# Banded attention in token order, with the output projection between its steps

## The chip, the cores and the metric

The kernel runs on all 8 cores of one Trainium2 chip. Each core computes one of the eight batch elements, with the same program and no exchange between the cores. The time is the device time of the slowest core in microseconds (us).

## The reference, cut to what matters

One encoder layer on 2048 tokens of width 1024. Two groups of eight heads of size 64 read one normalised input; group A attends to all tokens, group B to a band of 128 tokens on either side, with a learned sink and a position bias. Each group's output is multiplied by a gate. The two halves together go through one output projection, an RMS norm and a residual add.

```python
oa = global_attention(qa, ka, va) * jax.nn.silu(ga)
ob = window_attention(qb, kb, vb, rel_table, sink_b[l]) * jax.nn.silu(gb)
y = jnp.concatenate([oa, ob], axis=-1) @ w_out[l]
x = x + gate[:, None, :] * rms_norm(y, g_post[l])

# window_attention, for blocks n of 128 queries and their 3 blocks of keys
s = jnp.einsum('bnqkgd,bnskd->bnkgqs', qb, kb) * scale + bias
s = jnp.where(valid[None, :, None, None], s, MASK_VALUE)
e = jnp.exp(s - m)
p = e / (jnp.sum(e, axis=-1, keepdims=True) + jnp.exp(sk - m))
o = jnp.einsum('bnkgqs,bnskd->bnqkgd', p.astype(v.dtype), vb)
```

## The kernel before, in words

The program is written as one list of operations per engine. The helper `Prog` derives semaphore waits from declared reads and writes; each engine works through its list in the order in which the operations were added, and waits in front of an operation hold up all that follow on that engine. A read of a PSUM bank counts as a write there: two users of one bank follow each other in program order.

The stages follow one another: input norm and modulation, input projections, global attention (lines 749 to 838), banded attention (from line 847), output projection. The stages up to the end of global attention are not touched, apart from the layout of one table.

**Banded attention.** A group `g` is a pair of query blocks (256 tokens) and one of two key heads (four query heads each): sixteen groups, all pairs for the first key head and then all for the second. A group has three steps `c`, one for each of the key blocks before, at and after the queries; that makes 48 steps. Step `i`:

- `b_qk` (881, 884): scores in PSUM, by pairs of half-height matmuls of 256 columns, two pairs for the two query blocks. Steps alternate between banks 0/1 and 2/3. It is issued two steps ahead.
- `b_exp` (894): one exponential by ScalarE of 128x1024 from PSUM to one of two f32 buffers `etmpB` in SBUF. Then two multiplies (899) by the table `ET` (exponential of the bias, zero outside the band), 128x512 each, into bf16 tiles `PTB`; in two of three steps one of them runs on GpSimd (`pool`), the rest on VectorE.
- `b_pv` (916 to 938): a one-row matmul that adds the sink to the sums, then for each key block value matmuls and matmuls with ones, which make the sums. Half of the first query block's are issued in the group's second step, the rest in the third. Two pairs of banks (4/5, 6/7) alternate.
- `b_post` (946 to 956) of the group before, at the end of the third step: logarithms of the sums in two halves and one exponential of the negative on ScalarE, which gives the reciprocal; three products on VectorE, with the gate and with the two halves of the output, written over the gate in `GT`.

**Output projection.** `p5_block` handles 128 tokens: sixteen matmuls of 512 columns (981) into one of two bank pairs; square with running sum (985), logarithm and exponential of one column (988, 990) on ScalarE; scaling from PSUM (993) and residual add (997) on VectorE; store and the load of `x` three blocks ahead on SP's queue. All sixteen blocks come after the last group. The loop:

```python
for i in range(nB):
    b_exp(i)
    ...
    elif i + 2 < nB:
        b_qk(i + 2)
    if itersB[i][1] == 1:
        b_pv(itersB[i][0], 0)
    if itersB[i][1] == 2:
        b_pv(itersB[i][0], 1)
        if itersB[i][0] >= 1:
            gprev = itersB[i][0] - 1
            b_post(gprev)
```

Of the kernel before, what the change touches and what calls it, by code (L numbers as in the profile page):

```python
# [6 lines left out]
F32 = mybir.dt.float32  # L7
# [207 lines left out]
def build_program(stop=None):  # L215
# [29 lines left out]
    with contextlib.ExitStack() as stack:  # L245
# [81 lines left out]
        ET = f32v(o_ET, 3072).rearrange("p (h c q) -> p h c q", h=8, c=3)  # L327
# [108 lines left out]
        def btab_compute(h):  # L436
# [3 lines left out]
            for c in range(3):  # L440
                a_c = 257 - 128 * c
                P.add("dve", lambda e, c=c, a_c=a_c: e.tensor_copy(out=ET[:, h, c, :], in_=bank(pb)[:, a_c:a_c + 128]),
                      reads=[("ps", pb)], writes=[("ET", h)])

# [122 lines left out]
        if stop == 1:  # L567
# [8 lines left out]
            dump("ET", ET, [128, 8, 3, 128], F32)  # L576
# [273 lines left out]
        o_B = o_hT + 2560  # L850
        etmpB = [f32v(o_B + i * 1024, 1024).rearrange("p (u c) -> p u c", u=2) for i in range(2)]
        PTB = [bf16v(o_B + 2048 + i * 512, 512).rearrange("p (u c) -> p u c", u=2) for i in range(6)]
        RtB = Rt
        TtB = Tt

# [3 lines left out]
        def bsl(ap, blk):  # L859
            return ap[:, blk * 256:(blk + 1) * 256]  # L860

        groupsB = ([(kv, np_) for np_ in range(NT // 2) for kv in range(2)] if KNOBS.get("overlap5", False)
                   else [(kv, np_) for kv in range(2) for np_ in range(NT // 2)])
        itersB = [(g, c) for g in range(len(groupsB)) for c in range(3)]

        def b_valid(n, c):
            return 0 <= n - 1 + c < NT

        def b_qk(i):
            g, c = itersB[i]  # L870
            kv, np_ = groupsB[g]
            sL, sU = (0, 1) if (i % 2 == 0 or KNOBS.get("overlap5", False)) else (2, 3)
            for blk in range(2):
                n = 2 * np_ + blk
                if not b_valid(n, c):
                    continue
# [4 lines left out]
                P.add("pe", lambda e, blk=blk, ksl=ksl, nsl=nsl: e.matmul(bsl(bank(sL), blk), KB[0:64, kv, ksl],  # L881
                                                                          QB[0:64, 2 * kv:2 * kv + 2, nsl], start=True, stop=True),
                      reads=rd, writes=[("ps", sL)])
                P.add("pe", lambda e, blk=blk, ksl=ksl, nsl=nsl: e.matmul(bsl(bank(sU), blk), KB[64:128, kv, ksl],
                                                                          QB[64:128, 2 * kv:2 * kv + 2, nsl], start=True, stop=True),
                      reads=rd, writes=[("ps", sU)])

        def b_exp(i):
            g, c = itersB[i]
            kv, np_ = groupsB[g]  # L890
            sL, sU = (0, 1) if (i % 2 == 0 or KNOBS.get("overlap5", False)) else (2, 3)
            ei = i % 2
            slot = (g % 2) * 3 + c
            P.add("act", lambda e: e.activation(out=etmpB[ei], in_=psum[:, sL:sL + 2, :], func=AF.Exp, scale=0.125),  # L894
                  reads=[("ps", sL), ("ps", sU)], writes=[("etmpB", ei)])
            for u in range(2):
                et_ap = ET[:, 4 * kv:4 * kv + 4, c, :].rearrange("p (hh u) q -> p u hh q", u=2)[:, u, :, :].unsqueeze(1).broadcast_to([128, 2, 2, 128])
                eng = KNOBS.get("b_mul_eng", "pool") if (u == 0 and c != 2) else "dve"
                P.add(eng, lambda e, u=u, et_ap=et_ap: e.tensor_tensor(out=v4(PTB[slot][:, u, :]), in0=v4(etmpB[ei][:, u, :]), in1=et_ap, op=ALU.mult),  # L899
                      reads=[("etmpB", ei)] + [("ET", 4 * kv + j) for j in range(4)], writes=[("PTB", slot, u)])  # L900

        def b_pv(g, part):
            kv, np_ = groupsB[g]
            OB1, OB2 = (4, 5) if g % 2 == 0 else (6, 7)
# [196 lines left out]
```

How the kernel before makes its waits and increments, by code:

```python
    def emit(self, eng_name, eng, final_waits=()):  # L154
        waited = {}
        for op in self.ops[eng_name]:
            for d, kinds in op.deps.items():
                if not self._needs_wait(d, kinds, eng_name):
                    continue
                if d.kind == "dma":
                    sem, val = d.sem, d.sem_val
                else:
                    sem, val = self.eng_sem[d.eng], d.inc_val
                if waited.get(sem.num, 0) >= val:
                    continue
                eng.wait_ge(sem, val)
                waited[sem.num] = val
            ins = op.fn(eng)
            if op.kind == "dma":
                ins.then_inc(op.sem, 16)
            elif op.inc_needed:
                ins.then_inc(self.eng_sem[eng_name], 1)
        for sem, val in final_waits:
            eng.wait_ge(sem, val)
```

## Time and profile before

| | |
|---|---|
| Runs | 726.16, 722.1, 758.9 us; median 726.16 |
| Profiled execution: span of its slowest core | 719.8 us |
| Spans of the eight cores | 712.0 to 719.8 us |
| TensorE matmuls busy | 573.9 us (80%) |
| VectorE busy | 424.4 us (59%) |
| ScalarE busy | 474.2 us (66%) |
| GpSimd busy | 68.3 us (9%) |
| Mean granted TensorE clock, core 0 | 0.902 |

The span is the time from the first to the last instruction of the slowest core in one profiled execution. No other time of that execution is given, so the span stands for its own time; the runs are other executions, timed as a whole. Busy shares are averages over stages that differ much. The granted clock is a share of 2.4 GHz: 1.00 is that level and 0.50 is 1.2 GHz; values between are means of the two over time.

### The profile page before, as it was taken

The page shows a single profiled execution, that of the slowest core. Times are in us where ns is not written, and L with a number is a line of the kernel's source. Part 1 is how long each engine was busy: PE and PEld are TensorE (multiplying, and loading weights), DVE is VectorE, ACT ScalarE, POOL GpSimd, SP SyncE. Part 2 cuts the span into 40 slices and gives each one's busy share as a digit, 9 for nine tenths or more (in the row PEclk, how much of TensorE's full clock was granted, in tenths as well). Part 3 has the DMA queues.
Part 4 walks back from the last instruction along what each step waited for, and adds up shares of the span by engine and source line. Part 5 has one row for each costly group of instructions (what it writes and reads, how often), then busy time and mean ns, then how long its engine had stood idle before and what let it go on. Part 6 is the DMA issues. An engine that isn't in the chain of part 4 may idle for free.

```text
span 719.8 us, 13079 instructions; the slowest of 8 cores (712.0 to 719.8 us)
## 1 busy us (share of the span) xinstructions
PE 573.9 (80%) x3504; PEld 226.7 (31%) x3504; DVE 424.4 (59%) x534; ACT 474.2 (66%) x734; POOL 68.3 (9%) x60
## 2 busy tenths in 40 slices
PE   0223467887999988699999999999975877777995
PEld 0223123333444444122222222222222333332442
DVE  1223725545675556345566546664568999993775
ACT  3540237255314688899999999999974766762443
POOL 3000200000000000000000000000012344340000
PEclk9999989789999999799999999999995555657998
DMA  8999982122321300450000000000000000000886
GB/s 177 242 245 169 158 88 27 26 27 26 38 30 15 30 1 2 70 136 1 1 1 1 2 1 1 2 2 1 1 1 1 2 1 2 1 0 26 295 296 232
DMA packets 33342, 42.88 MB, mean 60 GB/s; under 512 B 16324, under 2 KB 25796, under 8 KB 33270
## 3 DMA queue, kind: packets, MB, share of 16 engines
q0 software_dynamic: 24064, 13.93, 15.7%
q1 hardware_dynamic: 9206, 28.12, 12.2%
q8 instruction: 30, 0.49, 0.3%
q14 instruction: 42, 0.34, 0.2%
HBM read 47.56 MB, written 8.40 MB: 78 GB/s over the span
## 4 chain that ended last, share of the span: by engine, by line
PE 68%; DMA 11%; DVE 11%; ACT 4%; issue 3%; another core or an unknown queue 1%; POOL 0%; DVEq 0%; ACTq 0%; POOLq 0%
PE psum L773 12%; PE psum L605 12%; PE psum L791 12%; PE psum L981 8%; PE psum L795 8%; DMA big<-w_ada 7%; DVE big L899 7%; PE psum L636 6%; DMA big<-w_in 4%; PE psum L929 3%; PE psum L935 2%; PE psum L438 1%; ACT big L614 1%; ACT big L612 1%
## 5 line engine op out<-in xcount | busy, mean ns | idle before, releaser
L781 ACT ACTIVATE big<-psum 128x1024 bf16<-128x1024 f32 x256 | 235.2, 1154 | 1.1 <-PE psum L775 1.0
L816 DVE RECIPROCAL big<-psum 64x512 f32<-64x512 f32 x16 | 53.6, 3350 | 101.1 <-PE psum L797 101.1
L605 PE MATMUL psum<-big 128*128 128x512 bf16 x448 | 101.5, 385 | 5.6 <-DMA big<-w_in 5.6
L791 PE MATMUL psum<-big 128*64 128x512 bf16 x256 | 103.8, 405 | 0.3 <-ACT big L781 0.3
L793 PE MATMUL psum<-big 128*64 128x512 bf16 x256 | 103.8, 406 | 0.0
L775 PE MATMUL psum<-big 64*128 64x512 bf16 x256 | 99.9, 391 | 0.0
L773 PE MATMUL psum<-big 64*128 64x512 bf16 x256 | 96.4, 377 | 2.4 <-ACT big L781 2.4
L797 PE MATMUL psum<-big 128*64 128x512 bf16 x256 | 97.5, 381 | 0.0
L795 PE MATMUL psum<-big 128*64 128x512 bf16 x256 | 97.5, 381 | 0.0
L899 POOL TENSOR_TENSOR big<-big 128x512 bf16<-128x512 f32 x32 | 46.5, 1474 | 301.3 <-ACT big L894 252.1
L894 ACT ACTIVATE big<-psum 128x1024 f32<-128x1024 f32 x48 | 47.4, 1022 | 38.2 <-DVE big L899 31.3
L899 DVE TENSOR_TENSOR big<-big 128x512 bf16<-128x512 f32 x64 | 63.4, 1046 | 2.5 <-ACT big L894 1.7
L636 PE MATMUL psum<-big 128*128 128x512 bf16 (+1 forms) x256 | 57.7, 385 | 8.1 <-DVE big L582 8.1
L605 PEld LDWEIGHTS psum<-big 128*128 128x128 bf16 x448 | 44.2, 99 | 58.7 <-issue 8.9
L981 PE MATMUL psum<-big 128*128 128x512 bf16 x256 | 58.2, 389 | 4.9 <-DVE big L956 4.9
L773 PEld LDWEIGHTS psum<-big 64*128 64x128 bf16 x256 | 23.7, 93 | 111.8 <-issue 111.8
L929 PE MATMUL psum<-big 128*64 128x256 bf16 x92 | 36.3, 394 | 24.5 <-DVE big L899 24.0
L817 DVE RECIPROCAL big<-psum 64x512 f32<-64x512 f32 x16 | 53.8, 3361 | 0.5
L618 DVE TENSOR_TENSOR big<-psum,big 128x512 bf16<-128x512 f32 x32 | 21.6, 689 | 42.8 <-ACT big L616 42.8
L791 PEld LDWEIGHTS psum<-big 128*64 128x64 bf16 x256 | 27.2, 106 | 59.3 <-issue 59.3
L471 PE MATMUL psum<-big 128*128 128x1 bf16 x128 | 4.0, 165 | 51.8 <-DMA big<-w_ada 51.8
L985 ACT ACTIVATE big<-psum 128x1024 bf16<-128x1024 f32 x16 | 16.4, 1023 | 35.4 <-PE psum L981 35.4
(114 smaller groups left out, 949.2 us busy)
## 6 DMA issues: line engine op xcount, KB each, us to landing
big<-x SPq DMA_DIRECT2D x32, 512.0 KB, 8.8
out<-big SPq DMA_DIRECT2D x16, 512.0 KB, 3.6
big<-w_ada POOLq DMA_DIRECT2D x6, 1024.0 KB, 34.9
big<-w_in POOLq DMA_DIRECT2D x14, 256.0 KB, 4.6
big<-w_out POOLq DMA_DIRECT2D x1, 2048.0 KB, 20.5
big<-scr SPq DMA_DIRECT2D x8, 192.5 KB, 3.4
big<-w_in POOLq DMA_DIRECT2D x1, 1024.0 KB, 70.4
big<-w_in POOLq DMA_DIRECT2D x1, 768.0 KB, 76.5
```

What stands on the lines that cost most here:

```text
L605: P.add("pe", lambda e, kc=kc, wi=wi, nt=nt, fb=fb: e.matmul(bank(fb), wbuf[wi][:, kc, :], hT[:, kc, nt * 512:(nt + 1) * 512], start=(kc = ...
L636: P.add("pe", lambda e, kc=kc, n=n, bb=bb, ncols=ncols, tsl=tsl: e.matmul(bank(bb)[:, 0:ncols], hT[:, kc, tsl], Wtok[:, kc, n * 512:n * 51 ...
L773: P.add("pe", lambda e: e.matmul(bank(sL), QKA[0:64, 4 + kv, ksl], QKA[0:64, hp, qsl], start=True, stop=True), reads=rd, writes=[("ps", sL)])
L775: P.add("pe", lambda e: e.matmul(bank(sU), QKA[64:128, 4 + kv, ksl], QKA[64:128, hp, qsl], start=True, stop=True), reads=rd, writes=[("ps" ...
L781: P.add("act", lambda e: e.activation(out=PT[pi], in_=psum[:, sL:sL + 2, :], func=AF.Exp), reads=[("ps", sL), ("ps", sU)], writes=[("PT", ...
L791: P.add("pe", lambda e: e.matmul(bank(OB1, slice(0, 64)), VA[:, kb, kv, :], PT[pi][:, 0, :], start=st, stop=sp_), reads=[("VA", kb), ("PT" ...
L793: P.add("pe", lambda e: e.matmul(bank(OB1, slice(64, 128)), ones_bf, PT[pi][:, 1, :], start=st, stop=sp_), reads=["ones_bf", ("PT", pi)], ...
L795: P.add("pe", lambda e: e.matmul(bank(OB2, slice(0, 64)), ones_bf, PT[pi][:, 0, :], start=st, stop=sp_), reads=["ones_bf", ("PT", pi)], wr ...
L797: P.add("pe", lambda e: e.matmul(bank(OB2, slice(64, 128)), VA[:, kb, kv, :], PT[pi][:, 1, :], start=st, stop=sp_), reads=[("VA", kb), ("P ...
L899: P.add(eng, lambda e, u=u, et_ap=et_ap: e.tensor_tensor(out=v4(PTB[slot][:, u, :]), in0=v4(etmpB[ei][:, u, :]), in1=et_ap, op=ALU.mult), ...
L929: P.add("pe", lambda e, blk=blk, kb=kb, ptl=ptl, first=first, last=last: e.matmul(bsl(bank(OB1, slice(0, 64)), blk), VB[:, kb, kv, :], ptl ...
L981: P.add("pe", lambda e, ch=ch, n=n, bb=bb: e.matmul(bank(bb), GT[:, ch, tsl], Wout[:, ch, n * 512:(n + 1) * 512], start=(ch == 0), stop=(c ...
```

## The change

Three things change in the last two stages.

The groups are ordered by tokens: both key heads of one pair of query blocks follow each other, so that the tokens of a pair are finished one pair after another. The exponential writes back into the PSUM bank that it read, and one VectorE multiply of 128x1024 takes it from there; the f32 buffers and GpSimd's multiplies go. At the edges of the sequence only the valid half is computed.

The value matmuls of a group are issued in one piece in the first step of the next group, together with one logarithm and one exponential of 128x512; its two products on VectorE come in the second step. All output sums use bank 4, all denominators bank 5.

The output projection becomes a stream of single matmuls. In every step five parts of it are issued, as far as tokens are finished, between the value matmuls and the scores of two steps later. During the banded loop all its blocks use banks 6 and 7; after the loop they rotate over three pairs. The residual add moves to GpSimd. The first loads of `x` wait for the end of global attention.

```diff
-        ET = f32v(o_ET, 3072).rearrange("p (h c q) -> p h c q", h=8, c=3)
+        ET = f32v(o_ET, 3072).rearrange("p (k c u q) -> p k c u q", k=2, c=3, u=2)
...
+        phA_all = [P.last["pe"], P.last["act"], P.last["dve"]]
+        PTB = [bf16v(o_hT + 4608 + i * 512, 512).rearrange("p (u b c) -> p u b c", u=2, b=2) for i in range(6)]
+        OB, SB = 4, 5
+        groupsB = [(kv, np_) for np_ in range(NT // 2) for kv in range(2)]
...
         def b_qk(i):
             g, c = itersB[i]
             kv, np_ = groupsB[g]
-            sL, sU = (0, 1) if (i % 2 == 0 or KNOBS.get("overlap5", False)) else (2, 3)
+            sL = 0 if i % 2 == 0 else 2
...
+                for u, rows in ((0, slice(0, 64)), (1, slice(64, 128))):
+                    P.add("pe", lambda e, u=u, rows=rows, blk=blk, ksl=ksl, nsl=nsl: e.matmul(
+                        bsl(bank(sL + u), blk), KB[rows, kv, ksl], QB[rows, 2 * kv:2 * kv + 2, nsl], start=True, stop=True),
+                        reads=rd, writes=[("ps", sL + u)])
...
         def b_exp(i):
...
-            P.add("act", lambda e: e.activation(out=etmpB[ei], in_=psum[:, sL:sL + 2, :], func=AF.Exp, scale=0.125),
-                  reads=[("ps", sL), ("ps", sU)], writes=[("etmpB", ei)])
-            for u in range(2):
...
-                eng = KNOBS.get("b_mul_eng", "pool") if (u == 0 and c != 2) else "dve"
-                P.add(eng, lambda e, u=u, et_ap=et_ap: e.tensor_tensor(out=v4(PTB[slot][:, u, :]), in0=v4(etmpB[ei][:, u, :]), in1=et_ap, op=ALU.mult),
...
+            view = psum[:, sL:sL + 2, :].rearrange("p u (b c) -> p u b c", b=2)[:, :, bs, :]
+            P.add("act", lambda e: e.activation(out=view, in_=view, func=AF.Exp, scale=0.125),
+                  reads=[("ps", sL), ("ps", sL + 1)], extra=phA_all if i < 2 else ())
+            et_ap = ET[:, kv, c, :, :].unsqueeze(2).broadcast_to([128, 2, nb, 256])
+            P.add("dve", lambda e: e.tensor_tensor(out=PTB[slot][:, :, bs, :], in0=view, in1=et_ap, op=ALU.mult),
+                  reads=[("ps", sL), ("ps", sL + 1)] + [("ET", 4 * kv + j) for j in range(4)], writes=[("PTB", slot)],
+                  extra=phA_all if i < 6 else ())
...
-        def b_pv(g, part):
+        def b_pv(g):
             for blk in range(2):
...
+                for u, sl in halves:
+                    P.add("pe", lambda e, u=u, sl=sl, blk=blk: e.matmul(bsl(bank(SB, sl), blk), ones_bf[0:1, :], esk_u[:, u, :, :],
...
                 for c in cs:
...
+                    for u, sl in halves:
+                        P.add("pe", lambda e, u=u, sl=sl, blk=blk, kb=kb, slot=slot, first=first, last=last: e.matmul(
+                            bsl(bank(OB, sl), blk), VB[:, kb, kv, :], PTB[slot][:, u, blk, :], start=first, stop=last),
+                            reads=[("VB", kb), ("PTB", slot)], writes=[("ps", OB)])
+                    for u, sl in halves:
+                        P.add("pe", lambda e, u=u, sl=sl, blk=blk, slot=slot, last=last: e.matmul(
+                            bsl(bank(SB, sl), blk), ones_bf, PTB[slot][:, u, blk, :], start=False, stop=last),
+                            reads=["ones_bf", ("PTB", slot)], writes=[("ps", SB)])
...
-            P.add("act", lambda e: e.activation(out=RtB[0:64, :], in_=bank(OB2, slice(0, 64)), func=AF.Ln), reads=[("ps", OB2)], writes=["RtL"])
-            P.add("act", lambda e: e.activation(out=RtB[64:128, :], in_=bank(OB1, slice(64, 128)), func=AF.Ln), reads=[("ps", OB1)], writes=["RtU"])
+        def b_post_act(g):
+            P.add("act", lambda e: e.activation(out=RtB, in_=bank(SB), func=AF.Ln), reads=[("ps", SB)], writes=["RtL", "RtU"])
+            P.add("act", lambda e: e.activation(out=RtB, in_=RtB, func=AF.Exp, scale=-1.0), reads=["RtL", "RtU"], writes=["RtL", "RtU"])
+
+        def b_post_dve(g):
...
             P.add("dve", lambda e: e.tensor_tensor(out=v4(TtB), in0=v4(RtB), in1=gview, op=ALU.mult),
...
+            P.add("dve", lambda e: e.tensor_tensor(out=gview, in0=v4(bank(OB)), in1=v4(TtB), op=ALU.mult),
+                  reads=[("ps", OB), "Tt"], writes=[("OGB", kv, np_)])
...
         def xr_load(tb):
-            P.dma("sp", ("xr", tb % 3), xr[tb % 3], x_v[tb], writes=[("xr", tb % 3)], extra=[ph2_last_dve, ph2_last_act])
+            P.dma("sp", ("xr", tb % 3), xr[tb % 3], x_v[tb], writes=[("xr", tb % 3)], extra=phA_all)

+        def p5_block(tb, pairs):
+            no = p5_no[0]
+            p5_no[0] += 1
+            b0 = pairs[no % len(pairs)]
...
+            for n in range(2):
                 for ch in range(8):
+                    P.add("pe", lambda e, ch=ch, n=n: e.matmul(bank(b0 + n), GT[:, ch, tsl], Wout[:, ch, n * 512:(n + 1) * 512],
...
+                    if n == 0 or ch < 7:
+                        yield
...
-            P.add("dve", lambda e: e.tensor_tensor(out=ytile[yi], in0=ytile[yi], in1=xr[xi], op=ALU.add),
+            P.add("pool", lambda e: e.tensor_tensor(out=ytile[yi], in0=ytile[yi], in1=xr[tb % 3], op=ALU.add),
...
+            yield
+        ready = [0]
+        def p5_stream():
+            for tb in range(NT):
+                while tb >= ready[0]:
+                    yield None
+                yield from p5_block(tb, (6,) if in_b[0] else (6, 0, 2))
...
+        def out_steps(n):
+            for _ in range(n):
+                if p5_no[0] > ready[0]:
+                    return
+                next(out_stream, None)
+        for t in range(3):
+            xr_load(t)
         b_qk(0)
+        b_qk(1)
         for i in range(nB):
+            g, c = itersB[i]
             b_exp(i)
+            if c == 0 and g >= 1:
+                b_pv(g - 1)
+                b_post_act(g - 1)
+            if c == 1 and g >= 1:
+                b_post_dve(g - 1)
+                if groupsB[g - 1][0] == 1:
+                    ready[0] = 2 * groupsB[g - 1][1] + 2
+            out_steps(5)
+            if i + 2 < nB:
                 b_qk(i + 2)
-            if itersB[i][1] == 1:
-                b_pv(itersB[i][0], 0)
-            if itersB[i][1] == 2:
-                b_pv(itersB[i][0], 1)
-                if itersB[i][0] >= 1:
-                    gprev = itersB[i][0] - 1
-                    b_post(gprev)
...
+        b_pv(len(groupsB) - 1)
+        b_post_act(len(groupsB) - 1)
+        out_steps(8)
+        b_post_dve(len(groupsB) - 1)
+        in_b[0] = False
+        ready[0] = NT
+        for _ in out_stream:
+            pass
```

## Rows read from the trace of the kernel before

**Rows 1.** Busy time of each engine by stage: PE, weight loads, VectorE, ScalarE, GpSimd, clock, DMA.
```profile
126.00:180.00 54.00, 44.47 (x173) 18.93 (x174) 27.32 (x59) 23.77 (x53) 1.75 (x2) 0.84 0.21 26
...
540.00:558.00 18.00, 10.97 (x82) 5.01 (x82) 15.15 (x18) 7.89 (x10) 5.18 (x4) 0.50 0.01 1
...
612.00:630.00 18.00, 13.55 (x112) 6.46 (x114) 16.43 (x21) 12.74 (x17) 7.36 (x6) 0.69 0.01 1
...
684.00:702.00 18.00, 18.00 (x84) 7.69 (x83) 13.00 (x11) 8.07 (x21) 0.00 (x0) 1.00 0.86 297
```

**Rows 2.** Timeline at the start of the banded stage: start, duration, instruction, idle before it.
```profile
543.93 0.68 DVE L848 CAST big<-big 1x1024 bf16<-1x1024 f32 x1 [0.17 <-DVE big L822]
...
544.76 0.39 PE L916 MATMUL psum<-big 1*64 1x256 bf16 x1 [7.32 <-DVE big L848]
```

**Rows 3.** Chain that ended last, from 540 us on: start, duration, line.
```profile
653.44 58.25 PE psum L981 x256
```

**Rows 4.** Groups of instructions, 548 to 655 us: count, busy, mean ns, idle before.
```profile
L899 DVE TENSOR_TENSOR big<-big 128x512 bf16<-128x512 f32 x60 | 60.9, 1070 | 1.7 <-ACT big L894 1.0 <-ACT big L946 0.3
L899 POOL TENSOR_TENSOR big<-big 128x512 bf16<-128x512 f32 x30 | 44.1, 1489 | 61.8 <-PE psum L938 42.1 <-ACT big L894 12.5 <-PE psum L932 7.1
L894 ACT ACTIVATE big<-psum 128x1024 f32<-128x1024 f32 x44 | 43.5, 1022 | 28.5 <-DVE big L899 22.8 <-PE psum L884 5.4
...
L956 DVE TENSOR_TENSOR big<-psum,big 64x512 bf16<-64x512 f32 x16 | 11.1, 695 | 0.5
L952 DVE TENSOR_TENSOR big<-big 128x512 f32<-128x512 f32 x16 | 11.1, 692 | 7.6 <-ACT big L948 7.6
```

**Rows 5.** Groups of instructions, 655 to 720 us.
```profile
L981 PE MATMUL psum<-big 128*128 128x512 bf16 x253 | 57.0, 386 | 0.0
...
L993 DVE SCALAR_TENSOR_TENSOR big<-psum,big 128x1024 f32<-128x1024 f32 x16 | 20.5, 1284 | 20.4 <-ACT big L990 20.4
L997 DVE TENSOR_TENSOR big<-big 128x1024 f32<-128x1024 f32 x16 | 19.6, 1225 | 2.8 <-DVE big L993 2.8
L985 ACT ACTIVATE big<-psum 128x1024 bf16<-128x1024 f32 x16 | 16.4, 1023 | 35.4 <-PE psum L981 35.4
```

**Rows 6.** Timeline of a group in the banded stage, 590 to 603 us.
```profile
590.70 1.02 ACT L894 ACTIVATE big<-psum 128x1024 f32<-128x1024 f32 x1 [1.80 <-DVE big L899]
...
592.22 0.59 ACT L947 ACTIVATE big<-psum 64x512 f32<-64x512 f32 x1
...
592.31 0.39 PE L929 MATMUL psum<-big 128*64 128x256 bf16 x1 [1.03 <-DVE big L899]
...
592.88 0.39 PE L881 MATMUL psum<-big 64*128 64x256 bf16 x1
...
593.56 1.94 ACT L894 ACTIVATE big<-psum 128x1024 f32<-128x1024 f32 x2
...
599.15 0.27 PE L929 MATMUL psum<-big 128*64 128x256 bf16 x1 [2.44 <-DVE big L899]
...
599.49 0.28 PE L881 MATMUL psum<-big 64*128 64x256 bf16 x1
...
600.94 0.42 PE L916 MATMUL psum<-big 1*64 1x256 bf16 x1
...
602.71 0.39 PE L881 MATMUL psum<-big 64*128 64x256 bf16 x1
```

**Rows 7.** Timeline at the start of the output stage.
```profile
659.28 1.02 ACT L985 ACTIVATE big<-psum 128x1024 bf16<-128x1024 f32 x1 [8.41 <-PE psum L981]
...
661.10 1.28 DVE L993 SCALAR_TENSOR_TENSOR big<-psum,big 128x1024 f32<-128x1024 f32 x1 [7.80 <-ACT big L990]
```

**Rows 8.** Timeline at the end of the span.
```profile
715.40 1.23 DVE L997 TENSOR_TENSOR big<-big 128x1024 f32<-128x1024 f32 x1 [0.17 <-DVE big L993]
```

**Rows 9.** DMA issues, 540 to 720 us: count, KB each, median us to landing.
```profile
big<-x SPq DMA_DIRECT2D x13, 512.0 KB, 5.7
```

More of the change, by code:

```diff
@@ L441, in btab_compute @@
                 a_c = 257 - 128 * c
-                P.add("dve", lambda e, c=c, a_c=a_c: e.tensor_copy(out=ET[:, h, c, :], in_=bank(pb)[:, a_c:a_c + 128]),
+                P.add("dve", lambda e, c=c, a_c=a_c: e.tensor_copy(out=ET[:, h // 4, c, h % 2, (h % 4 // 2) * 128:(h % 4 // 2 + 1) * 128], in_=bank(pb)[:, a_c:a_c + 128]),
                       reads=[("ps", pb)], writes=[("ET", h)])
@@ L871, in b_qk @@
             kv, np_ = groupsB[g]
-            sL, sU = (0, 1) if (i % 2 == 0 or KNOBS.get("overlap5", False)) else (2, 3)
-            for blk in range(2):
+            sL = 0 if i % 2 == 0 else 2
+            for blk in b_blocks(i):
                 n = 2 * np_ + blk
-                if not b_valid(n, c):
-                    continue
                 kb = n - 1 + c
@@ L925, in b_pv @@
                     first, last = (c == cs[0]), (c == cs[-1])
-                    ptl = bsl(PTB[slot][:, 0, :], blk)
-                    ptu = bsl(PTB[slot][:, 1, :], blk)
-                    rdp = [("PTB", slot, 0), ("PTB", slot, 1)]
-                    P.add("pe", lambda e, blk=blk, kb=kb, ptl=ptl, first=first, last=last: e.matmul(
-                        bsl(bank(OB1, slice(0, 64)), blk), VB[:, kb, kv, :], ptl, start=first, stop=last),
-                        reads=[("VB", kb)] + rdp, writes=[("ps", OB1)])
@@ L932, in b_pv @@
-                    P.add("pe", lambda e, blk=blk, ptu=ptu, first=first, last=last: e.matmul(
-                        bsl(bank(OB1, slice(64, 128)), blk), ones_bf, ptu, start=False, stop=last),
-                        reads=["ones_bf"] + rdp, writes=[("ps", OB1)])
-                    P.add("pe", lambda e, blk=blk, ptl=ptl, first=first, last=last: e.matmul(
-                        bsl(bank(OB2, slice(0, 64)), blk), ones_bf, ptl, start=False, stop=last),
-                        reads=["ones_bf"] + rdp, writes=[("ps", OB2)])
@@ L938, in b_pv @@
-                    P.add("pe", lambda e, blk=blk, kb=kb, ptu=ptu, first=first, last=last: e.matmul(
-                        bsl(bank(OB2, slice(64, 128)), blk), VB[:, kb, kv, :], ptu, start=first, stop=last),
-                        reads=[("VB", kb)] + rdp, writes=[("ps", OB2)])
-        def b_post(g):
+                    for u, sl in halves:
+                        P.add("pe", lambda e, u=u, sl=sl, blk=blk, kb=kb, slot=slot, first=first, last=last: e.matmul(
+                            bsl(bank(OB, sl), blk), VB[:, kb, kv, :], PTB[slot][:, u, blk, :], start=first, stop=last),
+                            reads=[("VB", kb), ("PTB", slot)], writes=[("ps", OB)])
@@ L953, in b_post @@
                   reads=["RtL", "RtU"] + gjobs, writes=["Tt"])
-            P.add("dve", lambda e: e.tensor_tensor(out=gview(slice(0, 64)), in0=v4(bank(OB1, slice(0, 64))), in1=v4(TtB[0:64, :]), op=ALU.mult),
-                  reads=[("ps", OB1), "Tt"], writes=[("OGB", kv, np_, 0)])
-            P.add("dve", lambda e: e.tensor_tensor(out=gview(slice(64, 128)), in0=v4(bank(OB2, slice(64, 128))), in1=v4(TtB[64:128, :]), op=ALU.mult),
-                  reads=[("ps", OB2), "Tt"], writes=[("OGB", kv, np_, 1)])
```

106 lines of the change are left out of this document (26 added, 80 removed).

## Prediction

> **What bounds it now.** I read the busy time by stage first, then the groups of instructions in the two stages that the change touches, then the timeline inside them. The stage windows [rows 1] show two stages with different limits. The banded stage runs from the cast that ends at 544.6 us [rows 2] to the first output matmul at 653.44 [rows 3]. In it VectorE is busy 16.43 us of 18 and TensorE's clock is at 0.50 to 0.69, so mostly at 1.2 GHz. Its sixteen groups (eight pairs of query blocks by two key heads) take 108.8 / 16 = 6.8 us each. VectorE is the limit there: four multiplies at 1.07 us, stretched because GpSimd reads the same kind of operand beside them (an unaccompanied product of the same size takes 0.69), and three of 0.69 [rows 4], sum 6.4. The output stage is TensorE alone: 18.00 of 18 at 2.4 GHz [rows 1], 256 matmuls in 58.25 us [rows 3], 57.0 / 253 = 0.225 each [rows 5]. Then the last block's tail. From 544.6 to the end at 719.8 there are 175 us, and everything before is the same in both kernels.
>
> So the promise is real: the matmuls of the second stage fit into TensorE's idle time in the first. What I have to find out is whether the new order still lets the engines work side by side.
>
> **What is removed and added, by engine and group.** VectorE: four multiplies become three of 128x1024 from PSUM. Nearest row: the 128x1024 PSUM product of the output stage, 1.28 [rows 5]; the two final products of half height become one, 0.69 [rows 4]. With the first post product that is 3 x 1.28 + 1.5 = 5.3, and 1.28 more for an output block. ScalarE: one logarithm less; the exponential now writes PSUM. No row shows that; its bounds are 0.9 and 1.3 around today's 1.02 [rows 4], and I take 1.02, since operand and size are the same. No engine's sum per group exceeds 7 us. The time is therefore decided by the waits.
>
> **The waits that the edit adds.** First: before, a score bank is free once the exponential has read it; now it is free only after the multiply, so the score matmuls of step i+2 wait for the multiply of step i. Second: the value matmuls of a group are issued after these score matmuls, all 28 in one piece, so they wait for the last multiply of their group. Third: logarithm and reciprocal of that group stand in ScalarE's queue ahead of the next exponential. TensorE does hold its queue order: at 592.31 it had waited 1.03 us for VectorE, and the scores behind it went only at 592.88, although the exponential that freed their bank had ended at 591.72 [rows 6].
>
> So one group is a chain. Start at the end of its predecessor's last multiply, at full clock:
> - hand-off 0.15 (cast ends 544.61, matmul 544.76 [rows 2]); scores 0.34 (two pairs and a switch, 599.15 to 599.49); at half clock 0.57 (592.31 to 592.88) [rows 6];
> - value matmuls: half clock 1.77 per block (600.94 to 602.71), so 3.54 for two; at full clock by the ratio 0.34 / 0.57 about 2.1;
> - to the logarithm 0.25; from the last logarithm to the next exponential 1.34 (592.22 to 593.56 [rows 6]); exponential 1.02; hand-off 0.15; multiply 1.28;
> - post products on VectorE, queued ahead of the third multiply: 1.5; multiply 1.28.
>
> Sum **9.4 us at full clock, 11.2 at half**, against 6.8 today, before a single output matmul.
>
> **The output blocks.** Five matmuls are put into each step from step 7 on (the first block pair is ready there): 41 steps give 205 of 256 steps, 12 whole blocks and 13 sixteenths. All in-loop blocks share one bank pair. So at each block's end the next block's first matmul waits for square, logarithm, exponential and scaling: from the square's start to the scaling 1.82 (659.28 to 661.10 [rows 7]), the scaling 1.28, hand-offs 0.3: 3.4 us in which TensorE holds not only output matmuls but the scores, and the value matmuls, queued behind. Counting sixteens against fives, ends fall into the second step of groups 3 to 7, the third step of 8 to 12, the first of 14 and 15, and none in 13. At full clock:
> - second step (5 groups): the scaling goes ahead of the third multiply, +1.28; then up to 4 matmuls more before the next values, mean +0.45: 11.1;
> - third step: values wait for scaling and remaining matmuls, +2.05 in four groups, none in one where the end falls on the step's end: 11.45 and 9.4;
> - first step (2 groups): square, logarithm and exponential, 1.70 of ScalarE, ahead of the next exponential, and 0.3 of scaling left over: 11.4.
>
> Groups 3 to 15 then take 5 x 11.1 + 4 x 11.45 + 9.4 + 2 x 11.4 + 9.4 = **143 us**. At half clock TensorE itself is the limit: 15 x 0.45 + 3 x 0.57 + 3.54 = 12.0 and the 3.4 us wait, 15.4; twelve such and one of 12.0 make **197**. Which of the two? The waits of 3.4 to 5 us alternate with dense work, as in the stretch 126 to 180, clock 0.84 [rows 1]; in the banded stage today it is 0.50 to 0.69. I take 0.8, so 0.4 of the time at the low level: 143 + 0.4 x 54 = **165 us**.
>
> **Start and end.** The first exponentials now wait for the cast. Group 0, with half a step missing: 4.7; groups 1 and 2 at the low clock with which the stage begins (0.50 [rows 1]): 10.8, and 11.5 with the first ten output matmuls in it. Together 27, so 571.6. After the last multiply: values and the last three matmuls of block 12 are done at 3.0, the reciprocal at 3.9, that block's scaling, which frees the banks, at 7.0; then 48 matmuls, 10.8, square to scaling 3.2, add and store.
> The add moves to GpSimd: 128x512 takes 1.49 there beside VectorE [rows 4], so 128x1024 is 2.5 to 3.0, against 1.23 on VectorE [rows 5]. In the loop it is covered by an 11 us block period; only the last one counts, +1.5. The store after it takes 719.8 - 716.6 = 3.2 [rows 8]. Tail: 27.
> The Trainium skill (GPSIMD Engine Reference, Engine selection) advises against just this, as two-input elementwise work is about twice as slow there; by its factor of 2 the last add would cost 1.2 more instead of 1.5, which changes nothing that matters here.
> GpSimd beside VectorE could also stretch VectorE: the ratio 1.07 / 0.69 over 3 us of add is 1.1 us a block, 13 us over twelve blocks; the least is nothing. I take nothing, because VectorE waits for about 4 of 11 us, and keep 13 for the range. The loads of x start later, at 544 instead of earlier, and land after 5.7 us [rows 9]; the first add comes about 35 us on, and SP's queue (store, then the load three blocks ahead) has 11 us per block. Nothing.
>
> **Sum.** 571.6 + 165 + 27 = 764 against the profiled 719.8, +44 (6%). The profiled execution's span lies 2.3 below the lowest of the runs and 6.4 below their median of 726.2; with about 3 us for what lies around the span I forecast **766 us**.
>
> **Rivals.** By the same sum the time stays as it is when a group costs (719.8 - 571.6 - 27) / 13 = 9.3 us, is 2% lower at 8.2 and 2% higher at 10.4; two per cent is about what a measurement of this kernel can tell from no change.
> - *Full clock throughout, and the block ends partly hidden* (10 us a group instead of 11): groups 1 and 2 give 4 back, 571.6 - 4 + 130 + 27 = 725, and 738 where nothing is hidden; with 3 around it 728 to 741. For it: TensorE's denser work, and 1.00 in the dense stages [rows 1]. Against it: every block end empties TensorE for over 3 us. Chance 0.18, two thirds of it within 2%.
> - *The clock stays low*: 571.6 + 197 + 30 = 799, 802 with what lies around. For it: 0.50 in today's banded stage, which has shorter holes. Against: at that level TensorE works 12 us of 15. Chance 0.12.
> - *Faster: the chain doesn't bind.* Its place is TensorE's queue between a group's last multiply and its logarithm. If matmuls behind a waiting one could go ahead, or ScalarE and VectorE had enough issued ahead to work through that gap, VectorE would limit: 3 x 1.28 + 1.5 + 1.28 + 0.3 of gaps = 6.9 a group, 544.6 + 16 x 6.9 + 27 = 682, 685 as a run. It decides once a group falls under 8.2. For it: no engine's own sum exceeds 7 us, and two score bank pairs are in flight. Against it: the order seen at 592.31 to 592.88, and that only one multiply, of 1.28, is left to do while values, logarithm and reciprocal (3.7 us) pass. Chance 0.13.
>
> **Numbers.** The forecast's own chance is 0.57; its range, with the low level's share from 0.1 to 0.7 (750 to 783) and some stretched VectorE, is 750 to 790. The range for 8 in 10 reaches to the partly hidden case below and to the low clock above: 728 to 800. Faster by over 2%: 0.13; within: 0.13; slower: 0.74 (0.57, 0.12 and the rest of the full-clock case).
>
> **What would show it.** Right: groups some 11 to 13 us apart in the banded stage; ScalarE idle between a group's first exponential and its logarithm, with TensorE as releaser; scores waiting for VectorE's multiply; holes of over 3 us in TensorE once a block, ended by the scaling; no engine over 75% busy; the stage beginning to end some 215 us. Wrong: VectorE over 85% busy there and groups under 8.5 us; a clock of 1.00 across the holes; multiplies far from 1.28 or exponentials far from 1.02; GpSimd's adds on the path before the last block.

## The result and the profile after

The changed kernel takes **765.21 us** (median of 4 runs, 764.66 to 768.55), the kernel before 724.6 (722.1 to 758.9): a ratio of **1.0604 [1.0561, 1.0647]**, slower, as forecast (766). In some executions of any of these kernels some of the cores run at a lower clock and take some per cent longer; these executions are left out of every comparison below, and only two of the three runs of the late restart still hold a few such cores.

| | before | after |
|---|---|---|
| profiled execution, span of its slowest core | 719.8 us | 763.4 us |
| banded stage: from the cast to the first output matmul; after: to the last multiply, with 13 of 16 output blocks begun or done | 108.8 us | 543.1 to 733.8: 190.7 us |
| what follows | 719.8 - 653.4 = 66.4 us | 763.4 - 733.8 = 29.6 us |

The stage windows of the changed kernel (columns as in rows 1):

```profile
540.00:568.00 28.00, 10.98 (x77) 4.75 (x78) 14.76 (x17) 10.19 (x13) 0.00 (x0) 0.50 0.16 57
...
604.00:622.00 18.00, 10.49 (x62) 3.69 (x63) 10.37 (x11) 7.74 (x15) 3.63 (x2) 0.74 0.18 60
...
694.00:712.00 18.00, 13.84 (x111) 6.03 (x109) 10.84 (x11) 9.90 (x15) 2.36 (x1) 0.99 0.25 88
```

```profile
571.00:735.00 164.00, 114.26 (x706) 44.39 (x704) 79.09 (x77) 68.61 (x113) 28.15 (x12) 0.77 0.22 76
```

No engine limits this stage any more. VectorE, 16.43 of 18 before [rows 1], is busy 79.09 of 164, TensorE 70%. The time is lost in waits; from 571 to 735 us the main ones on TensorE, VectorE and ScalarE are (waiting line, what released it, sum, times, longest):

```profile
DVE big L898 <- ACT psum L895: 71.3, 17, 7.0
...
ACT big L927 <- PE psum L922: 56.3, 13, 6.7
PE psum L957 <- DVE big L971: 42.0, 11, 4.7
...
ACT psum L895 <- PE psum L882: 28.0, 10, 5.0
...
PE psum L882 <- DVE big L898: 7.7, 8, 1.1
```

The logarithm (L927) waits for the last value matmul (L922) in 13 groups, the output matmuls (L957) for the scaling (L971) 11 times, and what stands behind each of them waits too. One group in the timeline (start, duration, instruction, idle before it; it answers to rows 6):

```profile
600.74 0.28 PE L922 MATMUL psum<-big 128*64 128x256 bf16 x2
600.95 1.25 PE L957 MATMUL psum<-big 128*128 128x512 bf16 x5
601.14 0.60 ACT L927 ACTIVATE big<-psum 128x512 f32<-128x512 f32 x1 [3.76 <-PE psum L922]
601.83 0.63 ACT L928 ACTIVATE big<-big 128x512 f32<-128x512 f32 x1
...
602.37 1.01 ACT L895 ACTIVATE psum<-psum 128x1024 f32<-128x1024 f32 x1
602.46 0.82 PE L957 MATMUL psum<-big 128*128 128x512 bf16 x3
603.47 1.23 DVE L898 TENSOR_TENSOR big<-psum,big 128x1024 bf16<-128x1024 f32 x1 [4.77 <-ACT psum L895]
603.65 1.02 ACT L963 ACTIVATE big<-psum 128x1024 bf16<-128x1024 f32 x1 [0.28 <-issue]
...
604.62 0.68 DVE L935 TENSOR_TENSOR big<-big 128x512 f32<-128x512 f32 x1
...
606.08 1.27 DVE L971 SCALAR_TENSOR_TENSOR big<-psum,big 128x1024 f32<-128x1024 f32 x1
...
607.50 1.01 PE L957 MATMUL psum<-big 128*128 128x512 bf16 x2 [4.22 <-DVE big L971]
...
608.44 0.61 PE L882 MATMUL psum<-big 64*128 64x256 bf16 x4
```

From 598.70, the end of a multiply, to 601.14 only TensorE works; then logarithm, reciprocal, exponential and multiply go one after the other (601.14 to 604.70). At 603.28 TensorE comes to a matmul of the next output block, whose banks the scaling frees at 607.35: it stands for 4.22 us. Behind it stay the next scores, which start at 608.44 although the multiply had freed their bank at 604.70. TensorE and VectorE take turns. The clock (column after the five engines) follows the hole:

```profile
600.00:603.00 3.00, 3.00 (x28) 1.36 (x26) 0.00 (x0) 1.77 (x3) 0.00 (x0) 1.00 0.16 63
603.00:606.00 3.00, 0.28 (x2) 0.00 (x0) 2.35 (x3) 2.54 (x6) 0.00 (x0) 0.96 0.01 3
606.00:609.00 3.00, 1.50 (x7) 0.29 (x8) 2.48 (x3) 0.27 (x1) 1.44 (x1) 0.50 0.00 0
609.00:612.00 3.00, 3.00 (x13) 0.81 (x11) 1.22 (x1) 1.01 (x1) 0.91 (x1) 0.50 0.42 154
612.00:615.00 3.00, 3.00 (x33) 1.80 (x31) 0.00 (x0) 0.61 (x2) 0.00 (x0) 0.90 0.64 203
```

TensorE works at 2.4 GHz before the hole and at 1.2 GHz for the first dense work after it.

### The profile page after: what moved, and what is told of

Read it like the earlier page. It is cut to its first block, busy times and chain, and to the rows that moved or that the text cites. A ratio compares the mean times of both kernels' runs of the same rounds, so it can differ in the third digit from the quotient of the medians.

```text
span 763.4 us, 12295 instructions; the slowest of 8 cores (756.8 to 763.4 us)
## 1 busy us (share of the span) xinstructions
PE 579.0 (76%) x3504; PEld 223.3 (29%) x3504; DVE 385.7 (51%) x486; ACT 462.1 (61%) x718; POOL 59.5 (8%) x44
## 4 chain that ended last, share of the span: by engine, by line
PE 65%; ACT 10%; DVE 8%; DMA 7%; issue 6%; another core or an unknown queue 2%; SPq 1%; POOLq 0%; DVEq 0%; ACTq 0%; POOL 0%
PE psum L772 12%; PE psum L604 11%; PE psum L790 11%; PE psum L794 7%; PE psum L957 7%; PE psum L635 5%; DMA big<-x 4%; DMA big<-w_in 4%; PE psum L918 2%; DVE big L971 2%; PE psum L922 2%; PE psum L882 2%; ACT psum L895 2%; ACT big L963 1%
## 5 line engine op out<-in xcount | busy, mean ns | idle before, releaser
L780 ACT ACTIVATE big<-psum 128x1024 bf16<-128x1024 f32 x256 | 235.2, 1154 | 1.6 <-PE psum L774 1.6
L957 PE MATMUL psum<-big 128*128 128x512 bf16 x256 | 83.7, 468 | 50.8 <-DVE big L971 45.9
L604 PE MATMUL psum<-big 128*128 128x512 bf16 x448 | 101.5, 385 | 5.8 <-DMA big<-w_in 5.8
L898 DVE TENSOR_TENSOR big<-psum,big 128x1024 bf16<-128x1024 f32 (+1 forms) x48 | 56.1, 1175 | 83.8 <-ACT psum L895 83.8
L975 POOL TENSOR_TENSOR big<-big 128x1024 f32<-128x1024 f32 x16 | 37.8, 2361 | 427.7 <-DVE big L971 427.7
L895 ACT ACTIVATE psum<-psum 128x1024 f32<-128x1024 f32 (+1 forms) x48 | 45.7, 966 | 41.2 <-PE psum L882 30.3
L604 PEld LDWEIGHTS psum<-big 128*128 128x128 bf16 x448 | 44.2, 99 | 58.9 <-issue 9.2
L927 ACT ACTIVATE big<-psum 128x512 f32<-128x512 f32 x16 | 9.6, 597 | 71.2 <-PE psum L922 71.2
L957 PEld LDWEIGHTS psum<-big 128*128 128x128 bf16 x256 | 24.4, 110 | 94.4 <-issue 82.9
L790 PEld LDWEIGHTS psum<-big 128*64 128x64 bf16 x256 | 27.2, 106 | 59.5 <-issue 59.5
L882 PE MATMUL psum<-big 64*128 64x256 bf16 x184 | 22.9, 333 | 26.4 <-DVE big L898 26.4
L617 DVE TENSOR_TENSOR big<-psum,big 128x512 bf16<-128x512 f32 x32 | 21.6, 689 | 41.0 <-ACT big L615 41.0
```

The lines of the kernel that those rows point to most:

```text
L604: P.add("pe", lambda e, kc=kc, wi=wi, nt=nt, fb=fb: e.matmul(bank(fb), wbuf[wi][:, kc, :], hT[:, kc, nt * 512:(nt + 1) * 512], start=(kc = ...
L780: P.add("act", lambda e: e.activation(out=PT[pi], in_=psum[:, sL:sL + 2, :], func=AF.Exp), reads=[("ps", sL), ("ps", sU)], writes=[("PT", ...
L790: P.add("pe", lambda e: e.matmul(bank(OB1, slice(0, 64)), VA[:, kb, kv, :], PT[pi][:, 0, :], start=st, stop=sp_), reads=[("VA", kb), ("PT" ...
L895: P.add("act", lambda e: e.activation(out=view, in_=view, func=AF.Exp, scale=0.125), reads=[("ps", sL), ("ps", sL + 1)], extra=phA_all if ...
L898: P.add("dve", lambda e: e.tensor_tensor(out=PTB[slot][:, :, bs, :], in0=view, in1=et_ap, op=ALU.mult), reads=[("ps", sL), ("ps", sL + 1)] ...
L957: P.add("pe", lambda e, ch=ch, n=n: e.matmul(bank(b0 + n), GT[:, ch, tsl], Wout[:, ch, n * 512:(n + 1) * 512], start=(ch == 0), stop=(ch = ...
```

## The experiments

Theory: the three waits that the prediction names (score bank freed only by the multiply, values behind those scores, reciprocal ahead of the next exponential), and TensorE's hold at each output block's end, make the loss. Rivals: the output matmuls themselves, the operand of the multiply in PSUM, the add on GpSimd.

**No output matmuls in the loop.**

```
-            out_steps(5)
```

> The changed kernel without the output matmuls between the steps: all sixteen output blocks come after the loop. Theory (the chain multiply, scores, values, logarithm, exponential, multiply binds by itself): groups stay at about 10.2 us, as groups 1 and 2 of the changed kernel take at the low clock, so 15 x 10.2 = 153 us for the loop, then sixteen blocks at 3.5 and the tail: about 770 us (760 to 780), no gain over 765. Rival (the output matmuls and their waits are what stretches the groups): groups fall to 7 us or less, about 723 us.

773.96 and 775.46 us; ratio 1.0746 [1.0641, 1.085], in the expected range. All sixteen output blocks come behind the loop, and it is still slow: the chain does it without them. One group on one core (start, duration, instruction, idle before it):

```profile
610.89 2.35 DVE L898 TENSOR_TENSOR big<-psum,big 128x1024 bf16<-128x1024 f32 x2
612.25 0.61 PE L882 MATMUL psum<-big 64*128 64x256 bf16 x4 [1.99 <-DVE big L898]
...
616.33 0.61 PE L882 MATMUL psum<-big 64*128 64x256 bf16 x4
616.53 0.60 ACT L927 ACTIVATE big<-psum 128x512 f32<-128x512 f32 x1 [5.13 <-PE psum L922]
...
617.75 1.92 ACT L895 ACTIVATE psum<-psum 128x1024 f32<-128x1024 f32 x2
618.86 1.23 DVE L898 TENSOR_TENSOR big<-psum,big 128x1024 bf16<-128x1024 f32 x1 [5.62 <-ACT psum L895]
```

The third multiply of the group is the first of the pair at 610.89 and ends at 612.1; the scores wait for it, the values wait for the scores (end 616.33), the logarithm for the values, the exponential for the reciprocal. The next such multiply starts at 621.47: 10.58 us a group.

**The reciprocal behind the second exponential.**

```
                 b_pv(g - 1)
-                b_post_act(g - 1)
             if c == 1 and g >= 1:
+                b_post_act(g - 1)
                 b_post_dve(g - 1)
```

> Logarithm and reciprocal of the previous group stand behind the second step's exponential in ScalarE's queue instead of ahead of it; nothing else. Theory: the second step's exponential and multiply (2.45 us) run beside the values and leave the chain. TensorE's own work with the 3.4 us hold at each block's end comes next (9.9 us a group at full clock, about 12 at the mean of both clocks): 735 to 755 us, groups of 10.5 to 12. Rival A (the hold is hidden, only the chain counts): groups of 7 to 9, 690 to 715 us. Rival B (ScalarE's order is nothing, the multiply's hold on the score banks is the price): 760 to 770 us.

740.81 us (one run; spans 731.7 to 739.3), as expected. In the change's own order the third wait alone is worth about 25 us.

**Five empty parts after a block's end**, so that the next block's first matmul comes later.

```
                 xr_load(tb + 3)
-            yield
+            for _ in range(6 if in_b[0] else 1):
+                yield
```

> After the end of each output block five parts of the stream stay empty, so the next block's first matmul is issued one step later; about 9.8 instead of 12.8 blocks fit into the loop, and three more blocks at 3.5 us come after it (+10.6). Theory: the hold of TensorE's queue goes, groups fall from 12.8 to about 10 (scaling still stands in VectorE's queue), the clock share rises: 730 to 750 us. Rival (the hold is hidden behind the chain): groups stay, the time rises by the three blocks to about 775 us.

746.26, 755.82 and 756.75; ratio 1.0444 [1.0298, 1.0589]. By the lowest run, the only one in the expected range, 19 us come back. The other two, the ones named above, give 9.

**Both**, with six parts a step instead of five:

```
-            out_steps(5)
+            out_steps(6)
```

> Both edits together: logarithm and reciprocal behind the second step's exponential, and five empty parts after each output block's end; six instead of five parts per step, so that 246 / 21 = 11.7 blocks fit into the loop. Theory (the chain and the hold are the two prices, and they add): groups of 8 to 9.5, 700 to 725 us, at or below the kernel before. Rival (something else, the clock or ScalarE's order of square and exponential, holds the group at 11 or more): 735 us or more, no better than either edit alone.

724.06 to 729.14; ratio 1.007 [1.0009, 1.0132]: two of five runs at the upper end of the expected range, three up to 4 us above it. Almost the whole loss is recovered (39 us), but there is no gain. With the gap put ahead of the block's square as well (and four empty parts after the block, seven parts a step):

```
+            for _ in range(4 if in_b[0] else 0):
+                yield
             yps = psum[:, b0:b0 + 2, :]
```

> As the run with both edits, but square, logarithm, exponential and scaling of an output block are also issued four parts after its last matmul, so that ScalarE does not stand waiting for that matmul ahead of the next step's exponential; seven parts per step, 24 parts per block, 12 blocks in the loop. Theory: where ScalarE's wait for the block's last matmul is on the path, groups fall by another 0.5 to 1 us, 695 to 715 us. Rival (that wait is covered): same as with both edits, within 5 us.

724.93 (one run): missed; the rival (the same within 5 us) stands.

**The exponential to SBUF** (32-bit; the bank is free after it; the multiply reads SBUF).

```
-            P.add("act", lambda e: e.activation(out=view, in_=view, func=AF.Exp, scale=0.125),
+            P.add("act", lambda e: e.activation(out=ev, in_=view, func=AF.Exp, scale=0.125),
...
-... in0=view, in1=et_ap, op=ALU.mult),
+... in0=ev, in1=et_ap, op=ALU.mult),
```

> The exponential writes to two f32 buffers in SBUF again, as before the change, and VectorE multiplies from there (both inputs in SBUF); scores are released by the exponential. Theory: the values still wait for the multiply, so the chain loses only the scores' 0.3 to 0.6 us per group: 757 to 763 us, or up to 780 if GpSimd's adds stretch the multiplies by 1.4 us a block as they stretched the product with the gate in groups 14 and 15 (2.05 against 0.68). Rival (the in-place exponential, which ties the score banks to the multiply, is the main price): groups fall by 2 us or more, below 735 us.

759.9 us (one run; spans 750.4 to 758.4), as expected: the work in place in PSUM is not the main price. The bank that is free earlier gives 5 us, although GpSimd's add now holds up some multiplies (36 at a mean of 1.34 us against 1.22).

**The residual add back on VectorE.**

```
-            P.add("pool", lambda e: e.tensor_tensor(out=ytile[yi], in0=ytile[yi], in1=xr[tb % 3]
+            P.add("dve", lambda e: e.tensor_tensor(out=ytile[yi], in0=ytile[yi], in1=xr[tb % 3]
```

> The changed kernel with the residual add on VectorE again, nothing else. Theory: the add (1.23) stands behind the scaling and ahead of a multiply on the chain in seven groups, +8 us; it spares 1.4 us of the stretched gate product in groups 14 and 15 and 1.1 us in the tail, together -4: 765 to 772 us, about +4. Rival (GpSimd's add is a price of the change, by contention or by its place): 755 us or less.

762.77 to 768.36; ratio to before 1.0601 [1.0525, 1.0677], that of the change. The rival falls; the 4 us expected on the other side are not seen either.

**A fixed place in the group**: 8 output matmuls in the second step, 8 in the third, the block's end in the next group's first step, with the reciprocal moved.

```
-                    if n == 0 or ch < 7:
-                        yield
+                    yield
...
-            out_steps(5)
+            out_steps(1 if c == 0 else 8)
```

> Reciprocal behind the second step's exponential, and the output block tied to the group: eight matmuls in the second step, eight in the third, its square to scaling in the first step of the next group, where ScalarE and VectorE wait for the values. One block per group, 14 in the loop, 2 after it. Theory (chain and hold are the two prices, and both are out now): TensorE 6.5 us and VectorE 6.6 us a group at full clock, groups of 7 to 8.5, tail about 20 us: 685 to 712 us, below the kernel before. Rival (the clock falls in the remaining waits, or the exponential in place still binds): groups stay at 9.5 or more, 720 us or more.

729.61 us (one run; spans 715.6 to 728.1): missed. Groups of 7.5 us alternate with groups of 13.1, since in every second group the first output matmul needs the products of its own step:

```profile
635.35 0.69 DVE L937 TENSOR_TENSOR big<-psum,big 128x512 bf16<-128x512 f32 x1 [0.17 <-DVE big L935]
...
636.40 3.09 PE L957 MATMUL psum<-big 128*128 128x512 bf16 x7 [3.87 <-DVE big L937]
639.42 0.61 PE L882 MATMUL psum<-big 64*128 64x256 bf16 x4
```

The same places with the reciprocal where the change has it (without the reciprocal's move):

> The same schedule of the output block, but logarithm and reciprocal back ahead of the second step's exponential, as in the change. Theory: the chain binds alone, without any hold of TensorE at a block's end: 9.0 to 9.4 us at full clock, and 1.7 more because square, logarithm and exponential of the block stand on ScalarE between reciprocal and exponential: groups of 10.5 to 11.5, 725 to 745 us. Rival (only the hold mattered): the same time as with the reciprocal moved, within 8 us.

792.14 us (one run): missed by far. From 571 to 720 us, on one core, its output matmuls wait for the products 41.6 us in 5 waits and for the scaling 21.6 in 5.

**A pair counts as finished one group later** (the lag), on top of the fixed place and the moved reciprocal:

```
-                if groupsB[g - 1][0] == 1:
-                    ready[0] = 2 * groupsB[g - 1][1] + 2
+                if g >= 2 and groupsB[g - 2][0] == 1:
+                    ready[0] = 2 * groupsB[g - 2][1] + 2
```

> The schedule of the group-wise run (eight output matmuls in a group's second step, eight in its third, the rest of the block in the first step of the next group, the reciprocal behind the second exponential), with one thing changed: a pair of tokens counts as finished one group later, so that no output matmul stands in the step whose products finish its tokens. Thirteen blocks lie among the steps (groups 3 to 15) and three behind them. Theory (the long groups of the group-wise run, 13.1 us against 7.5, were TensorE waiting some 4 us for the products of the same step, with the scores queued behind it, and the clock that fell in that hole): every group from 3 to 15 takes 7.5 to 8.5 us at a clock near 1.0, the wait of L957 for L937 is gone, and the run takes 690 to 710 us: undisturbed spans of the group-wise run (716 to 728), less five or six long groups by 5.6, plus one block of about 5 us behind the loop; faster than the kernel before. Rival (the three waits of the scores, the multiply and the values are the bound whatever the output matmuls do, and the short groups were short only because the long ones had done the work): groups alternate no longer, but take 9.5 to 10.5 us each, and the run stays at 720 to 730.

689.0 to 692.27 us; ratio **0.9575 [0.9523, 0.9626]**, spans 682.2 to 689.1: **4% faster than the kernel before and 10% faster than the change**, with the change's own instructions in another order. Its stage window (columns as in rows 1) and a group:

```profile
571.00:667.00 96.00, 84.68 (x695) 39.32 (x692) 84.54 (x75) 69.30 (x113) 28.23 (x12) 1.00 0.37 128
```

```profile
606.58 1.01 ACT L895 ACTIVATE psum<-psum 128x1024 f32<-128x1024 f32 x1
...
606.88 1.28 DVE L970 SCALAR_TENSOR_TENSOR big<-psum,big 128x1024 f32<-128x1024 f32 x1 [0.22 <-ACT big L967]
...
607.80 0.28 PE L922 MATMUL psum<-big 128*64 128x256 bf16 x2
...
608.21 0.60 ACT L927 ACTIVATE big<-psum 128x512 f32<-128x512 f32 x1 [0.62 <-DVE big L970]
608.33 1.90 PE L957 MATMUL psum<-big 128*128 128x512 bf16 x8
608.37 2.35 POOL L974 TENSOR_TENSOR big<-big 128x1024 f32<-128x1024 f32 x1 [5.38 <-DVE big L970]
...
609.70 1.58 DVE L935 TENSOR_TENSOR big<-big 128x512 f32<-128x512 f32 x1 [0.40 <-ACT big L928]
...
614.44 1.28 DVE L970 SCALAR_TENSOR_TENSOR big<-psum,big 128x1024 f32<-128x1024 f32 x1
```

From scaling to scaling 7.56 us; the second exponential (606.58) runs beside the values (to 608.1) instead of behind them, the scaling is over before the next output matmul is due, the clock is 1.00 throughout, and TensorE and VectorE are each busy 88%. The same with the exponential to SBUF (the edit shown above for it):

> The run with the lag, and the exponential written to SBUF as 32-bit numbers, so that the score bank is free after the exponential and not only after the multiply. Theory (with the holes gone, the bank's hold until the multiply has read it is what remains of the chain): 5 to 15 us under the run with the lag, as each of 48 steps can start its scores up to 1.2 us earlier. Rival (TensorE's own work, some 7.5 us of a group, fills the group by then): within 4 us of the run with the lag.

689.9 to 693.52; ratio 0.9606 [0.9544, 0.9667]. The same time, as the rival says; the 5 to 15 us of the theory don't come. But the rival's reason, TensorE's own work, isn't what the trace shows (TensorE is busy 84%). Two effects cancel. From the cast's end to the first scaling the run takes 27.2 us against 31.6 without this edit: there the bank that is free earlier does help. From the first to the thirteenth scaling it takes 96.9 against 91.1, since VectorE, which now reads both operands of its multiplies from SBUF, is busy 97% (its column is the third behind the length), and the product L935 of the run with the lag, here L937, takes 2.84 us in each of twelve groups instead of 1.5 in the mean:

```profile
571.00:667.00 96.00, 81.06 (x640) 36.08 (x641) 93.47 (x72) 65.20 (x106) 37.59 (x12) 1.00 0.37 128
```

```profile
580.36 2.84 DVE L937 TENSOR_TENSOR big<-big 128x512 f32<-128x512 f32 x1
```

What the first wait costs in the loop, with the others gone, this run therefore can't tell; the last section has what holds that product.

**The lag and the fixed place, with the reciprocal back in the first step** (as the change has it):

> The run with the lag (8 + 8 output matmuls, block end in the first step, a pair finished one group later), with the logarithm and the reciprocal put back where the change has them: in a group's first step, behind the values and ahead of the second exponential. Theory (that wait costs by itself: in the run with the lag a group takes 7.55 us, and there the second exponential starts 1.4 us ahead of the end of the values; here it has to wait for the end of the values and for 1.2 us of logarithm and reciprocal, some 2.6 us, with the third scores and 16 output matmuls behind it): groups of 10 to 11 us at full clock, 13 of them, so 30 to 45 us over the run with the lag, 720 to 735 for undisturbed runs, and more (760) where the clock falls in the gap. Rival (the output matmuls of the second and third step cover that wait, so only the stall on the products mattered): within 10 us of the run with the lag, 690 to 705.

763.61 to 765.06; ratio 1.0591 [1.0545, 1.0637]. The direction is the theory's; its sum at full clock (720 to 735) is missed, the case named last, with a falling clock, is near. A group takes 12.7 to 13.7 us; in this order the reciprocal's place alone costs about 75. Longest waits from 571 to 732 us, and a group:

```profile
DVE big L970 <- ACT big L967: 58.8, 11, 5.6
PE psum L957 <- DVE big L970: 52.7, 11, 5.0
ACT big L927 <- PE psum L922: 48.0, 13, 5.1
```

```profile
622.80 0.60 ACT L927 ACTIVATE big<-psum 128x512 f32<-128x512 f32 x1 [3.30 <-PE psum L922]
...
624.03 1.00 ACT L962 ACTIVATE big<-psum 128x1024 bf16<-128x1024 f32 x1
...
625.62 1.91 ACT L895 ACTIVATE psum<-psum 128x1024 f32<-128x1024 f32 x2
625.95 1.28 DVE L970 SCALAR_TENSOR_TENSOR big<-psum,big 128x1024 f32<-128x1024 f32 x1 [5.12 <-ACT big L967]
...
627.76 3.19 PE L957 MATMUL psum<-big 128*128 128x512 bf16 x7 [4.76 <-DVE big L970]
```

The logarithm waits for the values, and behind it on ScalarE stands not only the exponential but also the square of the finished block; so the scaling is late, the next block's matmuls (627.76) wait for its banks, and the clock falls (0.69 to 0.80 in the windows of this stretch). Here the third wait and the hold are one: the reciprocal's place makes the block's end late.

## Why the prediction was right, step by step

| step | predicted | measured |
|---|---|---|
| exponential in place; multiply from PSUM | 1.02; 1.28 | 1.01; 1.22 to 1.23 |
| chain of a group, low clock | 11.2 | 10.58 (no output matmuls, clock 0.50 to 0.55) |
| chain of a group, full clock | 9.4 | 8.8 (group 13, window 694 to 712, clock 0.99) |
| values of two blocks, low clock | 3.54 | 612.79 to 616.33: 3.54 |
| hold at a block's end | 3.4 | 42.0 / 11 = 3.8 |
| groups 3 to 15; clock | 165; 0.8 | 568.2 to 733.8: 165.7; 0.77 |
| first three groups; tail | 27; 27 | 25.1; 29.6 |
| sum, span | 764 | 763.4 |

- **The chain** is as drawn, and the run without output matmuls shows it alone. What was too dear are small terms: multiply 1.22, reciprocal to exponential 1.22 instead of 1.34, products 1.38 instead of 1.5. (The prediction's own terms at half clock add up to 11.1, not 11.2, and those from the stage's beginning to the end to 219, not some 215; measured are 10.58 and 220.3.) Of its three waits the first is the least: in the changed kernel the scores wait for the multiply 7.7 us in 8 waits.
- **The hold** was 0.4 short: the scaling also stands behind the two products of the second step on VectorE (604.62 to 606.08). The steps in which block ends fall came out as counted, but the holds of third steps are paid one group later than the sum puts them, since they delay values that are issued in the next group: groups 9 to 12 take 12.9 to 13.8 us, 8 and 13 take 11.7 and 8.8, where the prediction had 12 and 13 as the short ones. That changes no sum.
- **The clock** was the open choice: 0.8 was taken between 143 us at full and 197 at half clock, and the mean of 0.77 lies near it, so neither the rival with full clock nor the one with low clock came. Groups 3 to 7 take 13.2 to 13.6 against 12.8 from the prediction's terms (11.1 + 0.4 x 4.3), group 13 8.8 against 10.4; these cancel in the sum. That the sum came within 1 us is luck: on the profiled core the stage begins 1.5 us earlier than in the kernel before (543.1 against 544.6) and its first three groups take 1.9 less than put, and the longer tail gives back 2.6 of that.
- **The tail** is 2.6 longer: block 12's scaling ends 8.05 us after the last multiply instead of 7.0, and the 48 matmuls take 12.4 instead of 10.8 (8.75 us for the first 32, at a mean clock of 0.81). The last add takes 2.34 us:

```profile
756.46 1.28 DVE L971 SCALAR_TENSOR_TENSOR big<-psum,big 128x1024 f32<-128x1024 f32 x1 [2.35 <-ACT big L968]
```

```profile
757.94 2.34 POOL L975 TENSOR_TENSOR big<-big 128x1024 f32<-128x1024 f32 x1 [1.29 <-DVE big L971]
```

- **GpSimd's add** in the loop was costed at nothing, and moving it back changes nothing in this order. It took 2.34 us against 1.225 on VectorE [rows 5], 1.9 times. The Trainium skill (GPSIMD Engine Reference, Engine selection) has a factor of about 2; the trace agrees.
- **The rivals.** The faster one (6.9 us a group, 685 us) named the right place, TensorE's queue between a group's last multiply and its logarithm, and fell because nothing there goes ahead of a waiting instruction. The run with the lag makes by its order the overlap that this rival assumed: 7.56 a group, 689 us.
- What the prediction did not see: that its third wait and its hold can be tied. In the change's own order they about add up: moving the reciprocal alone gives back 25 us, the late restart alone 9 to 19, both together 39. In the fixed order with the lag they don't: that order alone gives nothing (764 us against 765), and with the reciprocal moved as well 75.

## What to carry over

Where all engines' sums fit and the time still grows, draw the chain of one round through the queues, and see which instruction stands ahead of one that could run: here a logarithm that waits for all value matmuls stood ahead of an exponential that waited for nothing. When work is put between steps, give each part a fixed step, such that everything it reads was finished a step or more earlier and the bank it writes was freed before; a part whose place drifts by five sixteenths per step meets every bad place in turn. A stall that also lowers TensorE's clock is paid again in the dense work after it, as the 3 us at clock 0.50 behind the hole show. And try edits together where one wait stands behind another: here the new order alone gave nothing, the moved reciprocal alone 25 us, the two together 75. A trace of the run that "changes nothing" may still show two effects that cancel, as the exponential to SBUF did.

## What the runs showed of the hardware

VectorE's product of two SBUF operands (L935) takes 0.68 us alone; beside GpSimd's add it ends about 0.55 us after the add's end, whenever it began: add to 718.48, product to 719.03 here, add to 610.72, product to 611.28 in the run with the lag (group above).

```profile
715.85 1.22 DVE L898 TENSOR_TENSOR big<-psum,big 128x1024 bf16<-128x1024 f32 x1
716.98 2.05 DVE L935 TENSOR_TENSOR big<-big 128x512 f32<-128x512 f32 x1
```

```profile
716.13 2.35 POOL L975 TENSOR_TENSOR big<-big 128x1024 f32<-128x1024 f32 x1 [11.11 <-DVE big L971]
```

The multiply from PSUM that overlaps the same add keeps its 1.22. It is no stretch by a ratio, as the prediction's bound of 13 us supposed, but a wait. The Trainium skill (SBUF — State Buffer, Who interferes with whom) describes it as an exclusive lock on a port pair that the two engines share; the trace agrees. In the changed kernel it strikes two of thirteen products in the loop (2.7 us). In the run with the lag it strikes twelve of thirteen (571 to 665 us), mean 1.51 over all, 13 x (1.51 - 0.68) = 10.8 us on an engine that is 88% busy; whether that time would come back with the add elsewhere was not tried. With the multiplies reading SBUF as well, the product takes 2.84 in each of twelve groups and the add itself 3.13 instead of 2.35.
